# The routing stretch between a mixer and a mixture of experts, rewritten: an unnormalised router input, the norm applied per token, and the first gather without the list

**Trace summary.** The page is one execution under the profiler, slowest core; times in us unless marked ns, Lnnn a source line. Parts: engine busy times, 40 slices in busy tenths (PEclk is TensorE's granted clock), DMA queues, the critical chain, the costliest instruction groups (busy, mean ns, idle before and its releaser), DMA issues.

```text
span 1513.9 us, 29608 instructions
## 1 busy us (share of the span) xinstructions
PE 1311.5 (87%) x11392; PEld 714.8 (47%) x11393; DVE 353.4 (23%) x934; ACT 285.3 (19%) x515; POOL 24.7 (2%) x17
## 2 busy tenths in 40 slices
PE   7999999999999699999999987978888878776665
PEld 3788787888888434343334332322323223222112
DVE  5400335711311412221221211211112112111102
ACT  3001932111200212222121211211111111111101
POOL 1000000000030000000000000000000000000000
PEclk9999999999999799999999999989999899898877
DMA  9722345444357467969999999999999999999994
GB/s 357 293 86 81 137 162 205 176 163 149 125 187 282 163 270 291 404 263 373 400 414 398 422 422 422 421 421 422 422 421 421 422 421 422 422 422 422 422 421 199
DMA packets 68791, 482.48 MB, mean 319 GB/s; under 512 B 7660, under 2 KB 9037, under 8 KB 10734
## 3 DMA queue, kind: packets, MB, share of 16 engines
q1 hardware_dynamic: 68236, 480.30, 78.1%
q10 hardware_dynamic: 386, 1.32, 0.3%
q0 software_dynamic: 128, 0.26, 0.0%
HBM read 480.80 MB, written 1.05 MB: 318 GB/s over the span
## 4 chain that ended last, share of the span: by engine, by line
PE 59%; DMA 18%; SPq 9%; DVE 7%; issue 4%; ACT 3%; DVEq 0%; ACTq 0%
DMA mem<-in_wexp 18%; PE bank L806 16%; PE bank L408 15%; PE bank L829 9%; SPq L322 8%; PE bank L418 5%; PE bank L777 3%; PE bank L426 1%; PE bank L815 1%; DVE mem L1514 1%; DVE mem L1518 1%; PE bank L801 1%; PE bank L659 1%; DVE mem L1509 1%; PE bank L836 1%
## 5 line engine op out<-in xcount | busy, mean ns | idle before, releaser
L806 PE MATMUL bank<-mem 128*32 128x512 f32 x3264 | 422.9, 654 | 81.5 <-DMA mem<-in_wexp 81.5
L408 PE MATMUL bank<-mem 128*128 128x256 f32 x1280 | 280.9, 380 | 1.7 <-DVE mem L1196 1.7
L806 PEld LDWEIGHTS bank<-mem 128*32 128x32 f32 x3264 | 102.0, 114 | 359.0 <-DMA mem<-in_wexp 197.3
L408 PEld LDWEIGHTS bank<-mem 128*128 128x128 f32 x1280 | 242.1, 190 | 38.2 <-issue 6.1
L829 PE MATMUL bank<-mem 128*32 128x256 f32 x3264 | 199.8, 383 | 10.6 <-DMA mem<-in_wexp 10.3
L1508 DVE TENSOR_SCALAR mem<-bank 128x256 f32<-128x256 f32 x51 | 21.7, 425 | 509.9 <-PE bank L806 509.9
L829 PEld LDWEIGHTS bank<-mem 128*32 128x32 f32 x3264 | 96.0, 110 | 92.1 <-issue 26.2
L1075 ACT ACTIVATE mem<-mem 128x256 f32<-128x256 f32 x51 | 21.2, 416 | 455.3 <-DVE mem L1508 455.3
L1075 ACT ACT_TABLE_LOAD x51 | 65.4, 1283 | 44.4 <-issue 44.0
L777 PE MATMUL bank<-mem 32*128 32x256 f32 x832 | 60.5, 404 | 12.7 <-ACT mem L1084 10.1
L418 PE MATMUL bank<-mem 128*128 128x256 f32 x320 | 69.7, 379 | 0.0
(11 more groups left out here) (272 smaller groups left out, 836.4 us busy)
## 6 DMA issues: line engine op xcount, KB each, us to landing
mem<-in_wexp SPq DMA_DIRECT2D x384, 1024.0 KB, 25.8
mem<-in_wmix SPq DMA_DIRECT2D x68, 1024.0 KB, 6.1
mem<-in_xt SPq DMA_DIRECT2D x4, 512.0 KB, 7.0
mem<-in_window SPq DMA_DIRECT2D x1, 1024.0 KB, 11.8
out_t<-mem SPq DMA_DIRECT2D x8, 128.0 KB, 1.8
mem<-in_cons SPq DMA_DIRECT2D x1, 866.0 KB, 4.8
mem<-in_bup ACTq DMA_DIRECT2D x3, 256.0 KB, 7.2
mem<-in_hw SPq DMA_DIRECT2D x1, 512.0 KB, 9.9
```

Source lines behind the costliest of these rows:

```text
L408: last = mm(half(j, m), w[:, k, m * P:m * P + P], rhs[:, k, :], start=(k == 0), stop=(k == KT - 1))
L806: last = mm(bank[0][32 * q:32 * q + 32, :], xe[:, k % 2, k // 2, :], w[:, q * 512:q * 512 + 512], start=False, stop=(k == KT - 1))
```

**Starting point.**

| what | before |
| --- | --- |
| time, median of 3 runs | 1514.49 us (1512.52 to 1516.03) |
| the profiled execution: its own time, and span | 1515.68 us, span 1513.9 us |
| TensorE matmul busy in the span | 1311.5 us (87%) |
| VectorE, ScalarE busy | 353.4 us (23%), 285.3 us (19%) |
| last matmul of `out` to the first `up` matmul of the expert loop, in the chain | 496.47 to 529.50 us |
| mean DMA rate, whole span | 319 GB/s |

**Reference program.**

```python
def rms_norm(x, w):
    y = xf * lax.rsqrt(jnp.mean(xf * xf, axis=-1, keepdims=True) + EPS)
    return y * w

x = x + g1 * mixer_post(o_x, rest_x, rows, lp)               # ... @ w_out
hx2 = rms_norm(x, lp["norm_ffn"]) * (1.0 + sc2) + sh2
x = x + g2 * moe(hx2, w_router, b_router, w_up, b_up, w_down, b_down)
return rms_norm(x, norm_final)

def moe(h, ...):                                             # N_EXPERTS = 32, TOP_K = 4
    logits = t @ w_router + b_router                         # t: 256 x 1024
    top_val, top_idx = lax.top_k(logits, TOP_K)
    top_w = jax.nn.softmax(top_val, axis=-1)
    gates = jnp.einsum('nk,nke->ne', top_w, one_hot(top_idx, N_EXPERTS))
    for e in range(N_EXPERTS):
        u = t @ w_up[e] + b_up[e]                            # 1024 -> 2048
        glu = jnp.minimum(u[:, 0::2], SWIGLU_LIMIT)
        lin = jnp.clip(u[:, 1::2], -SWIGLU_LIMIT, SWIGLU_LIMIT)
        a = glu * jax.nn.sigmoid(SWIGLU_ALPHA * glu) * (lin + 1.0)
        out = out + gates[:, e:e + 1] * (a @ w_down[e] + b_down[e])   # 1024 -> 1024
    return out
```

**Change tried.** The router matmuls and the token transposes read `xres` times a per-channel factor, without the norm of the token and without the shift. The sum of squares goes into the same PSUM bank as the partial logits. The work for the first four channel blocks stands ahead of unit 3 of `out`. The logits are made from the partial sums, the token's factor and a row `base` (shift times router weights, plus bias); the token's factor goes into the copy of the turned tokens, and the shift is added to the gathered rows after they are turned back, now on VectorE instead of ScalarE, in every pass. The places of the tokens are computed with tokens on partitions, the first `pick` comes straight from them, and the key is compared without a turn of its own. Gates come from an exponential of all logits. The router weights are loaded earlier. Cut to its core:

```diff
@@ tensor engine @@
             projection("out", sma, units=range(3), arriving=lambda k: (sem("evac_hyo"), k // 2 + 1))
-            pe.wait_ge(sem("evac_out"), 1)
...
+
+            def part(k):
+
+                g = k % 3
                 pe.wait_ge(sem("hx2_ready"), k + 1)
-                g = k % 4
...
+                mm(bank[0][32 * g:32 * g + 32, 0:T], wrt[:, k, :], hxx[:, k, :], start=(k < 3),
+                   stop=(k >= KT - 3))
+                pe.wait_ge(sem("sq_ready"), 8 + k + 1)
+                mm(bank[0][96:128, 0:T], ones[:, 0:32], squared(8, k), start=(k == 0),
+                   stop=(k == KT - 1)).then_inc(sem("sq_used"), 1)
+
+            def turn_tokens(k):
+
+                for t in range(TT):
                     last = pe.transpose(bank[4 + 2 * t + k // 4][:, (k % 4) * P:(k % 4) * P + P],
                                         hxx[:, k, t * P:t * P + P], ident)
                     if k % 4 == 3:
                         last.then_inc(sem("tok_turned"), 1)
 
-            turn_tokens(0)
-
+            pe.wait_ge(sem("router_loaded"), 32)
+            pe.wait_ge(sem("evac_out"), 1)
+            pe.wait_ge(sem("onorm_read"), 2)
+            for k in range(4):
+                part(k)
+                turn_tokens(k)
+            projection("out", sma, units=[3])
+            pe.wait_ge(sem("evac_out"), 3)
+            for k in range(4, 6):
+                part(k)
+                turn_tokens(k)
+            for k in range(KT):
+                mm(bank[1][0:1, 0:E], mod[:, 3, k, 0:1], wrt[:, k, :], start=(k == 0), stop=False)
+            mm(bank[1][0:1, 0:E], ones[0:1, 0:1], brt, start=False, stop=True).then_inc(sem("logit_mm"), 1)
+            for k in range(6, KT):
+                part(k)
+            pe.wait_ge(sem("crow_ready"), 1)
+            mm(bank[2][:, 0:E], ones[0:1, :], crow, start=True, stop=True).then_inc(sem("logit_mm"), 1)
+            for k in range(6, KT):
+                turn_tokens(k)
             pe.wait_ge(sem("parts_ready"), 1)
             for t in range(TT):
-                dst = bank[1][:, t * E:t * E + E]
-                mm(dst, ones[0:1, :], brt, start=True, stop=False)
-                last = mm(dst, parts[:, t * P:t * P + P], C("stack"), start=False, stop=True)
+                last = mm(bank[1][:, t * (E + 1):(t + 1) * (E + 1)], parts[:, t * P:t * P + P], C("stack"),
+                          start=True, stop=True)
             last.then_inc(sem("logit_mm"), 1)
-            turn_tokens(1)
 
             pe.wait_ge(sem("sel_ready"), 1)
-            cnt_ps, start_ps, n_ps, ends_ps, order_ps = (
-                bank[1][0:96, 64:65], bank[1][0:96, 66:67], bank[1][0:1, 68:69], bank[1][0:1, 96:128],
-                bank[1][0:1, 128:160])
+            pe.wait_ge(sem("evac_out"), 4)
+            mm(bank[3][:, 0:E], earlier, sel[:, 0, :], start=True, stop=True)
+            mm(bank[3][:, E:2 * E], every, sel[:, 0, :], start=True, stop=False)
+            mm(bank[3][:, E:2 * E], earlier, sel[:, 1, :], start=False, stop=True).then_inc(sem("route_mm"), 1)
             for t in range(TT):
-                last = mm(cnt_ps, sel[:, t, :], ones[:, 0:1], start=(t == 0), stop=(t == TT - 1))
+                mm(bank[0][0:96, 0:E], ones[:, 0:96], sel[:, t, :], start=(t == 0), stop=(t == TT - 1))
+            for t in range(TT):
+                for g in range(3):
+                    last = mm(bank[0][32 * g:32 * g + 32, E:E + 1], sel[:, t, :], ones[:, 0:1], start=(t == 0),
+                              stop=(t == TT - 1))
             last.then_inc(sem("route_mm"), 1)
+            pe.wait_ge(sem("pos_ready"), 1)
             for t in range(TT):
-                last = pe.transpose(bank[2][0:32, t * P:t * P + P], sel[:, t, 0:E], ident)
+                last = pe.transpose(bank[2][0:32, t * P:t * P + P], posm[:, t, :], ident)
             last.then_inc(sem("route_mm"), 1)
-            pe.wait_ge(sem("diag_ready"), 1)
...
             pe.wait_ge(sem("zero_ready"), 1)
-            for b in range(4):
-                pe.wait_ge(sem("tok_ready"), b + 1)
+            for n, b in enumerate((0, 2, 1, 3)):
+                pe.wait_ge(sem("tok_ready"), n + 1)
                 mm(bank[4 + b][:, :], zero[:, 0:P], zero, start=True, stop=False, skip_group_check=True)
-            pe.wait_ge(sem("items_ready"), 1)
...
+            pe.wait_ge(sem("sorted"), sorted_("diag"))
+            mm(bank[1][0:E, 0:96], ones[0:E, 0:E], diag3, start=True, stop=True).then_inc(sem("route_mm"), 1)
+            pe.wait_ge(sem("sorted"), sorted_("seat"))
+            mm(bank[0][0:1, 64:96], C("sort", 2, 3, p=E), seat, start=True, stop=True)
+            mm(bank[0][0:1, 96:128], cnt[0:E, 3:4], upto, start=True, stop=True).then_inc(sem("route_mm"), 1)
+            pe.wait_ge(sem("sorted"), sorted_("pass"))
+            mm(bank[1][0:96, 128:129], tri, cnt[0:E, 3:4], start=True, stop=True).then_inc(sem("route_mm"), 1)
+
             def rows():
 
                 for t in range(TT):
@@ -779,13 +786,25 @@
                                   skip_group_check=True)
                 last.then_inc(sem("scattered"), 1)
 
-            pe.wait_ge(sem("tok_ready"), 4)
             pe.wait_ge(sem("pick_ready"), 1)
             rows()
+            pe.wait_ge(sem("gate_ready"), 1)
+            pe.wait_ge(sem("rows_ready"), 1)
+            for t in range(TT):
+                last = pe.transpose(bank[2][0:32, t * P:t * P + P], gate_[:, t, :], ident)
+            last.then_inc(sem("route_mm"), 1)
             pe.wait_ge(sem("xrow_ready"), 1)
             turn_rows()
+            pe.wait_ge(sem("items_ready"), 1)
+            for t in range(TT):
+                mm(bank[1][:, t * MAXI:t * MAXI + MAXI], posT[:, t * P:t * P + P], TQ, start=True, stop=True)
+            pe.wait_ge(sem("rows_ready"), 2)
+            for t in range(TT):
+                last = mm(bank[1][:, (TT + t) * MAXI:][:, 0:MAXI], gateT[:, t * P:t * P + P], TQ[0:E, :],
+                          start=True, stop=True)
+            last.then_inc(sem("route_mm"), 1)
...
@@ scalar engine @@
             act_fn(csil[:, 0, 0:1], eps, ACT.Sqrt)
+            act_fn(back, C("mask", 0, T), ACT.Copy, scale=0.0).then_inc(sem("back_ready"), 1)
+            act_fn(ysb, C("mask", 0, T), ACT.Copy, scale=0.0).then_inc(sem("y_ready"), 1)
             for k in range(KT):
                 if k % 2 == 0:
                     ac.wait_ge(sem("evac_out"), k // 2 + 1)
                 act_fn(squared(8, k), xres[:, k, :], ACT.Square).then_inc(sem("sq_ready"), 1)
-            root(8, 0, T)
...
+            ac.wait_ge(sem("logit_mm"), shown("row"))
+            act_fn(crow, bank[1][0:1, 0:E], ACT.Copy).then_inc(sem("crow_ready"), 1)
+            ac.wait_ge(sem("sq_used"), 8 + KT)
+            act_fn(parts, half(0, 0), ACT.Copy).then_inc(sem("parts_ready"), 1)
+            ac.wait_ge(sem("logit_mm"), shown("base"))
+            act_fn(base, bank[2][:, 0:E], ACT.Copy).then_inc(sem("base_ready"), 1)
+            ac.wait_ge(sem("logit_mm"), shown("logits"))
+            act_fn(rstd2, bank[1][:, 0:TT * (E + 1)].rearrange("p (t e) -> p t e", t=TT)[:, :, E], ACT.Sqrt,
+                   scale=1.0 / D, bias=eps).then_inc(sem("rms"), 1)
             act_fn(csil[:, 1, 0:1], eps, ACT.Exp)
-            for b in range(4):
-                ac.wait_ge(sem("tok_turned"), b + 1)
+            ac.wait_ge(sem("rstd_ready"), 1)
+            for n, b in enumerate((0, 2, 1, 3)):
+                ac.wait_ge(sem("tok_turned"), n + 1)
                 act_fn(tok[:, b // 2, (b % 2) * 512:(b % 2) * 512 + 512], bank[4 + b][:, :],
-                       ACT.Copy).then_inc(sem("tok_ready"), 1)
+                       ACT.Copy, scale=rstd2[:, b // 2:b // 2 + 1]).then_inc(sem("tok_ready"), 1)
             ac.wait_ge(sem("top_ready"), 1)
             for t in range(TT):
                 act_fn(ew[:, t, :], m8[:, t, 0:4], ACT.Exp, bias=nm[:, t:t + 1],
                        accum_out=es[:, t:t + 1]).then_inc(sem("top_exp"), 1)
-            ac.wait_ge(sem("list_ready"), 4)
-
-            act_fn(back, C("mask", 0, T), ACT.Copy, scale=0.0).then_inc(sem("back_ready"), 1)
-            act_fn(ysb, C("mask", 0, T), ACT.Copy, scale=0.0).then_inc(sem("y_ready"), 1)
+            for t in range(TT):
+                act_fn(full[:, t, :], logit[:, t, :], ACT.Exp, bias=nm[:, t:t + 1]).then_inc(sem("top_exp"), 1)
+            ac.wait_ge(sem("route_mm"), routed("turned_pos"))
+            act_fn(posT[0:E, :], bank[2][0:32, 0:T], ACT.Copy).then_inc(sem("rows_ready"), 1)
 
...
-            def turned_rows():
-                act_fn(xe.rearrange("p b q s -> p (b q s)"), half(3, 1),
-                       ACT.Copy).then_inc(sem("xe_ready"), 1)
-
             ac.wait_ge(sem("gathered"), 1)
             rows()
-            ac.wait_ge(sem("rows_turned"), 1)
-            turned_rows()
+            ac.wait_ge(sem("route_mm"), routed("turned_gate"))
+            act_fn(gateT, bank[2][0:32, 0:T], ACT.Copy).then_inc(sem("rows_ready"), 1)
```

(199 more changed lines are left out.)

53 lines of the change are left out of this document (12 added, 41 removed).

**Estimate beforehand.** The prediction took a serial chain before the first pass to bind where the change acts, with DMA setting the pace afterwards. A first pass 7.5 us earlier gave 1514.5 - 7.5 = 1507.0 us, range 1502.5 to 1511.5.

**Outcome.** The kernel now needs 0.96% less time.

The kernel after takes 1499.97 us (median of 4 runs, 1498.74 to 1500.41), against 1514.22 us for the kernel before on the same chip (4 runs, 1512.52 to 1516.03). The ratio is 0.9904, 95% interval 0.9889 to 0.9919.

A forecast was written before the change was run, and what follows sets the result against it.

The forecast's parts named there:

- A serial chain binds, and its gain reaches the end: From unit 3's last matmul to the first pass, 33.0 us; shortening it shifts the expert loop, nearly all reaching the end.
- the ring of weights is full during the chain: Before the first pass: the weight ring is full, so weights restart only when that pass frees places.
- Up to the logits I expect almost nothing: Stretch up to the logits: reciprocal, scale and shift go, but unit 3 moves later; logits near 509 us, as before.
- the push of 3.9: Router parts and transposes for four blocks ahead of unit 3 push that unit about 3.9 us later.
- Logits to gather to first pass: Behind the logits: gather starts at about 516 us, first pass near 522, 7.5 us earlier than 529.50.
- partly under its copies: Gates and item columns come behind the gather, partly under its copies, about 3 us more than before there.
- the early gather: First gather no longer waits for list, turned gates, item columns and copies; starts at about 516 us instead of 524.8.
- The single reduction: Behind the logits: one reduction instead of three saves 1.05 of 1.58 us.
- The shift on VectorE would cost nothing in the loop: In each pass: the added shift replaces an equally long copy, about 0.4 us, costing nothing in a DMA-bound loop.
- The way to the other side that the prediction named: Expert loop: VectorE shift delays 51 passes by 0.25 us each, 12.8 less 7.5, ending near 1520; chance of slower 0.03.

**Why the prediction was wrong.**

The direction and the main mechanism, a shorter serial chain, were right, the size was half of what was measured. The time fell by 14.25 us (1514.22 to 1499.97), and 7.5 had been forecast. Point by point:

- **A serial chain binds, and its gain reaches the end: right.** With 11.8 us of idle work put back into the new kernel's chain, everything else kept, it took 1511.53 us, 11.56 more. From the first expert pass to the last landed weights both kernels take 963 to 964 us. The shorter chain is the main cause of the outcome: between the end of unit 2 (the third of four) of the last mixer projection and the first pass, 41.7 us became 29.5 (42.0 in a second profile of the kernel before), 12.2 to 12.5 us less. One premise was loose: that the ring of weights is full during the chain. Its last two early chunks landed only at about 531 us in the kernel before and 523 in the new one, behind the start of the first pass in both. The next chunk was issued at 542.61 and 530.41 us, when the second pass freed a place, 13.1 and 12.6 us behind the start of the first pass. So the weights do restart behind the first pass, whenever that comes.
- **"Up to the logits I expect almost nothing": the step that failed.** The prediction had the work of four channel groups (router part, sum of squares, token turns), now ahead of unit 3, push that unit by 3.9 us and leave 7.5 us of TensorE work behind it, logits near 509 us. Measured: unit 3 ended 2.4 us later (498.92 against 496.47; 0.5 of it because unit 2 itself ended later), 4.8 us of work followed (498.92 to 503.75), and the logits were ready at 504.70 against 508.96. The mis-sized term is the block of work per channel group: it was priced at about 1.40 us (the push of 3.9 plus the 1.73 of sums of squares that stood there before, over four), with the router part and the sum of squares one after the other, and takes 0.92. The router part fills 32 of TensorE's columns and the sum of squares another 32, so they run side by side, 0.55 us for the pair. With the sum of squares widened to 128 columns and the banks kept apart, the block took 1.40 us, the logits came 20.8 us behind unit 2 (16.4 in the new kernel, 21.1 in the old), and the kernel took 1504.18 us. So some 4 us of the gain hang on this (4.2 measured, about 0.2 of it for a copy which that edit adds), and with a block of 1.40 us the stretch up to the logits would have gained almost nothing, as forecast.
- The Trainium skill, "TensorE: Matmul & The Clock Gate", Part 3, "The mechanism", says that small tiles of the array hold separate weights and compute at the same time on different output slices. The traces agree: records of the pair start at most 10 ns apart (498.85 and 498.85, 499.08 and 499.09 us). The profile before showed it already. The 64 matmul records of 128x512 for an expert's first weights (`up`), which write four groups of 32 columns, took 8.74 us in the first pass. At the mean of 654 ns that the profile gives for one of them, 64 in a row would be 42 us, 4.8 times as much. Records of full width overlap too, but less: the 32 of unit 3 took 6.92 us, where 32 at their mean of 380 ns would be 12.2, 1.8 times as much. The spans of such groups should have set the price.
- **Standing ahead of unit 3 was no cost and no gain in itself.** With the work of the first four channel groups moved back behind that unit the kernel took 1499.61 us, logits 16.4 us behind unit 2. The amount of work on TensorE between the two marks counted, not its order.
- **Logits to gather to first pass: right in its sum, not in its terms.** The forecast had 7 us to the gather (509 to 516) and about 6 from there; measured 7.5 (504.70 to 512.21) and 5.6 (to 517.83), 13.1 instead of 20.5. But it had put the gates and item columns behind the gather at about 3 us more than before, and a gather 8.8 us earlier (524.8 to 516) less 3 is 5.8, not 7.5; only the words "partly under its copies" stood for the rest. Measured, the stretch behind the gather grew by 0.9 us (4.7 to 5.6) and the gather came 8.3 us sooner behind the logits, which makes 7.4. Of this the early gather is 3.8 us: with the gather put back behind the item columns the kernel took 1503.79 us. The single reduction is 0.98 (1.58 to 0.60). The rest, among it the shorter steps for places, key and gates, was not taken apart by a run.
- **The shift on VectorE would cost nothing in the loop: right.** With the rows copied on ScalarE in the loop as before, and the shift left out there, the kernel took 1499.92 us. The way to the other side that the prediction named, 12.8 us of loss over 51 passes, did not happen.
- **What stays open: the last 1 to 2 us.** 12.2 to 12.5 us are shown in the chain, the medians differ by 14.25 (13.5 with 13 further runs of the kernel before, 1513.51). The kernel with the idle work put back, its first pass at 530.17 us beside 529.50 and 530.75 of the kernel before, was still 2.0 us faster than that one. The tail behind the last weights took 20.9 us in one profile of the kernel before, with TensorE granted 0.57 of its clock there, and 16.7 in another at 1.00; in the new kernel it took 16.0 at the full clock. So a low clock can add 4 us to an execution, but it is not the whole remainder: with the full clock in both tails the spans still differed by 14.4 us, 12.5 of them in the chain, 0.7 in the tail, 0.8 in the loop and 0.5 ahead of the end of unit 2. The last of these is no more than what two profiles of the kernel before differ by (1.0 us). How often the tail of the kernel before has the low clock is not known, and no run takes the rest apart.
- **The sum with the right term.** With the block priced at what it takes, the forecast would have been some 4 us lower, near 1503, and its range, moved with it to about 1498.5 to 1507.5, would have held the time.

**What to carry to other kernels.**

Where the weight stream restarts only behind a serial chain, price the chain between two fixed marks and take its change as the first estimate of the change of the kernel (here 12.2 to 12.5 us of 14.25, and 11.56 us for 11.8 put in). Price small matmuls by the span of their group and not by the mean of one: those that write different 32-column groups of the output overlapped here, and one beside a neighbour that left columns free cost nothing (0.55 us for the pair, 0.55 for the router part alone). Moving such work ahead of a large block gained and lost nothing here, where TensorE had no gap to fill.

**What the runs showed of the hardware that was not expected.**

- A matmul of 128x256 in float32 with 32 stationary columns beside another of 32 columns: 0.55 us for both. With 128 stationary columns behind one of 32: 0.55 + 0.63 us. Two such pairs directly behind each other took 0.98 us where all had 32 columns, and 2.35 where the second of each had 128.
- A reciprocal of 128x256 on VectorE took 1.76 us, of 128x240 1.66, where a multiply of the same size took 0.3 to 0.5. Of 128x2, as per-token factors allow, it took 0.18.
- The granted clock in the tail differed between executions of one unchanged kernel, 0.57 and 1.00 of full, worth 4 us. The Trainium skill, "TensorE: Matmul & The Clock Gate", "What's actually happening", says that the same kernel can meet different numbers of slow matmuls at its start from run to run. The two profiles of before show such a difference at the end of the kernel, 9.91 against 5.94 us for the same 48 records.
- Ahead of the first pass TensorE stood for 1.07 us with the turn of the gathered rows as its last work (1.18 in the kernel before), and for 0.26 with the item columns as its last, four matmuls of 1.04 us in all behind another four. The profile shows nothing that it waited for, and no run shows what fills this time.
